# A width-31 depthwise convolution on TensorE, moved from 128x128 block matrices to 64x64 tiles of the array

**Profile.** One profiled execution on the slowest core, in us unless ns is written; L12 is line 12 of the kernel. 1 busy time (PEld: TensorE's weight loads), 2 busy tenths in 40 slices (PEclk: granted clock), 3 DMA queues, 4 the chain that ended last, 5 costly groups with the idle time before them and its releaser, 6 DMA issues.

```text
span 1480.2 us, 28522 instructions; the slowest of 8 cores (1470.1 to 1480.2 us)
## 1 busy us (share of the span) xinstructions
PE 1378.0 (93%) x9196; PEld 698.6 (47%) x9196; DVE 899.7 (61%) x1419; ACT 662.6 (45%) x1163; POOL 328.4 (22%) x833
## 2 busy tenths in 40 slices
PE   2599999999998999999998999998999899999994
PEld 1245556575553455555544444555544344444441
DVE  2287888877677253353347887888766724543345
ACT  3446677567004323323336666766710442223323
POOL 3132231123210222222222322213121122222220
PEclk9899999999999999999999999999999999999997
DMA  9777574559995353453454665443486335553453
GB/s 170 144 81 118 80 108 73 77 87 175 165 216 100 48 72 41 62 75 45 57 115 73 147 124 87 71 68 62 75 146 146 57 55 79 76 79 45 64 77 116
DMA packets 118126, 138.91 MB, mean 94 GB/s; under 512 B 28240, under 2 KB 69216, under 8 KB 117984
## 3 DMA queue, kind: packets, MB, share of 16 engines
q0 software_dynamic: 73664, 99.84, 47.4%
q1 hardware_dynamic: 44320, 37.24, 9.4%
HBM read 213.93 MB, written 12.32 MB: 153 GB/s over the span
## 4 chain that ended last, share of the span: by engine, by line
PE 85%; DVE 5%; DMA 3%; issue 3%; ACT 2%; POOL 1%; SPq 0%; DVEq 0%; ACTq 0%; POOLq 0%
PE psb L372 37%; PE psb L611 23%; PE psb L425 5%; PE psb L585 5%; PE psb L542 4%; PE psb L633 4%; PE psb L532 3%; DVE GT L889 2%; DMA X<-xT 2%; PE psb L476 1%; PE psb L397 1%; DMA WB<-w_in 1%; POOL ST L1239 1%; ACT FT L855 1%; DVE GV L1141 1%
## 5 line engine op out<-in xcount | busy, mean ns | idle before, releaser
L611 PE MATMUL psb<-H,WB 128*128 128x512 bf16 (+1 forms) x1920 | 366.8, 351 | 7.0 <-DVE H L898 4.8
L372 PE MATMUL psb<-H,WB 128*128 128x512 bf16 (+1 forms) x1896 | 356.5, 347 | 2.3 <-DVE US L1005 2.2
L841 ACT ACTIVATE UPB<-psb 128x512 bf16<-128x512 f32 (+1 forms) x240 | 123.3, 532 | 390.4 <-PE psb L611 368.5
L611 PEld LDWEIGHTS psb<-H,WB 128*128 128x128 bf16 x1920 | 173.5, 99 | 197.3 <-issue 21.6
L372 PEld LDWEIGHTS psb<-H,WB 128*128 128x128 bf16 x1896 | 170.3, 98 | 180.6 <-issue 3.3
L929 DVE SCALAR_TENSOR_TENSOR X<-psb,MOD,X 128x512 f32<-128x512 f32 x224 | 164.9, 749 | 102.6 <-PE psb L372 60.6
L1141 DVE SCALAR_TENSOR_TENSOR GV<-psb,PV,FT 128x512 bf16<-128x512 f32 (+1 forms) x120 | 71.8, 664 | 255.2 <-ACT FT L855 255.2
L372 PE MATMUL psb<-GV,WB 128*128 128x512 bf16 (+1 forms) x800 | 148.7, 347 | 0.0
L1198 POOL DMA_DIRECT2D WB<-w_in x104 | 55.4, 534 | 269.6 <-PE psb L372 102.6
L372 PEld LDWEIGHTS psb<-GV,WB 128*128 128x128 bf16 x800 | 71.8, 98 | 75.5
L663 ACT ACTIVATE SQ<-X 128x512 bf16<-128x512 f32 (+1 forms) x104 | 52.1, 547 | 114.4 <-DVE X L929 65.6
(11 more groups left out here) (140 smaller groups left out, 1663.0 us busy)
## 6 DMA issues: line engine op xcount, KB each, us to landing
WB<-w_in POOLq DMA_DIRECT2D x104, 256.0 KB, 5.5
WB<-w_up POOLq DMA_DIRECT2D x96, 256.0 KB, 4.9
X<-xT SPq DMA_DIRECT2D x48, 256.0 KB, 5.9
WB<-w_ada POOLq DMA_DIRECT2D x48, 256.0 KB, 7.4
WB<-w_dn POOLq DMA_DIRECT2D x96, 128.0 KB, 2.9
yT<-X SPq DMA_DIRECT2D x32, 256.0 KB, 2.6
WB<-w_ro POOLq DMA_DIRECT2D x32, 160.0 KB, 4.7
UP<-US SPq DMA_DIRECT2D x64, 64.0 KB, 4.2
```

What stands on the lines that cost most here:

```text
L372: ins = e.matmul(PSB[b][:, 0:ct.cn], lhsT=wt[:, k, :], rhs=rhs(k, ct), start=(k == 0), stop=(k == kc - 1))
L611: ins = e.matmul(PSB[b][:, 0:ct.cn], lhsT=wt[:, k, :], rhs=hr(k, ct), start=(k == 0), stop=(k == 7))
L841: e.activation(out=ct.halo_w(UPB, ub + GF * half + k2, 2), in_=ps(ct, "up", p, c, ct.idx), func=AF.Copy).then_inc(*up_a.up("up", p, c, ct. ...
```

**Timings so far.**

| | before |
|---|---|
| time, median of 3 (lowest to highest) | 1474.71 us (1474.69 to 1475.79) |
| the profiled execution: its time, its span | 1481.78 us, 1480.2 us (cores 1470.1 to 1480.2) |
| busy share: TensorE, VectorE, ScalarE, GpSimd | 93%, 61%, 45%, 22% |
| chain that ended last: TensorE, of it the convolution's line 542 | 85%, 4% |
| GpSimd's tail copy (line 1239) in the same chain | 1% |
| stretch 1010 to 1040 us: TensorE busy, granted clock | 25.17 of 30 us, 0.89 |
| stretch 1040 to 1070 us: TensorE busy, granted clock | 30.00 of 30 us, 1.00 |

**Task.**

```python
# D_MODEL = D_CONF = 1024, D_RNN = 1280, D_FF = 3072, CONF_K = 31
h = _rmsnorm(x, g_norm1) * (1 + scale1) + shift1
conf_v, conf_g, rnn_x, rnn_gate, mg_a, mg_b = split(h @ w_in)
u = conf_v * sigmoid(conf_g)
u, new_conf_buf = _causal_dwconv(conf_buf, u, w_conf_dw, b_conf_dw)   # width 31, each channel alone
u = silu(_layernorm(u, g_conf_ln, b_conf_ln))
y_a = u @ w_conf_out
# y_b: width-4 convolution of rnn_x, gates, a linear scan, @ w_rnn_out
x = x + gate1 * ((sigmoid(mg_a) * y_a + sigmoid(mg_b) * y_b) @ w_out)
# then up projection, width-3 convolution, gelu gate, down projection, final norm
```

**Patch.** A 128x128 matmul of the convolution becomes matmuls in 64x64 tiles of the array: the partitions hold two halves of 64, each with four phases of 16 channels. Four groups are done together, with four banks claimed at the start; two row halves `h` and two groups `j` fill the four tiles. `CW` has half the columns and a ring of 10. Each phase transfer of 32 partitions is split into two of 16. ScalarE, instead of GpSimd, keeps the tails. The order of channels in the vectors and in the rows of the output projection's weights follows on the host, and the statistics' matrix `OB` sums over the new phases.

```diff
-    NWB, NCW = 8, 5
+    NWB, NCW = 8, 10
-    CW = alloc("CW", [128, NCW, NT * 4, 32], BF16)
+    CW = alloc("CW", [128, NCW, NT * 4, 16], BF16)
...
-                    elif what == "cv":
-                        b = bank(conv_a, p, i)
-                        counts.bank[("conv", p, i)] = b
-                        w.wait_ge(*cw_v.at(p, i))
+                    elif what == "cv" and i % 4 == 0:
+                        bc = [bank(conv_a, p, i + g) for g in range(4)]
+                        for g in range(4):
+                            counts.bank[("conv", p, i + g)] = bc[g]
+                            w.wait_ge(*cw_v.at(p, i + g))
...
-                        for a in range(NT):
-                            ins = e.matmul(PSB[b][:, 0:NPH], lhsT=CW[:, i % NCW, 4 * a:4 * a + 4, :], rhs=UP[:, i, a:a + NPH], start=(a == 0), stop=(a == NT - 1))
...
+                        for m in (0, 2):
+                            for c0, cn, o, step in ((0, NPH, 0, 1), (NPH, 2 * NS, NB + NPH, NS))[:2 if p == 0 else 1]:
+                                for a in range(NT):
+                                    for h in range(2):
+                                        for j in range(2):
+                                            g = i + m + j
+                                            ins = e.matmul(PSB[bc[m + h]][64 * j:64 * j + 64, c0:c0 + cn], lhsT=CW[64 * h:64 * h + 64, g % NCW, 4 * a:4 * a + 4, :],
+                                                           rhs=UP[64 * h:64 * h + 64, g, o + step * a:o + step * a + cn], start=(a == 0), stop=(a == NT - 1))
+                                        if a == NT - 1 and c0 + cn == ncol:
+                                            ins.then_inc(*mm.up("conv", p, i + m + h))
...
                     elif what == "cv":
-                        w.wait_ge(*mm.at("conv", p, i))
-                        w.wait_ge(*halo_p.at("uh", p, i // 4))
+                        if i % 4 == 0:
+                            ch = i // 4
+                            w.wait_ge(*u_in[ch].at(p))
+                            tail = UP[:, i:i + 4, NPH:NPH + NB]
+                            if last:
+                                e.activation(out=st("conf_p", 32 * ch, 32).rearrange("p (g n) -> p g n", n=NB), in_=tail, func=AF.Copy, scale=0.5).then_inc(*uh_a.up(p, ch))
+                            else:
+                                e.activation(out=UH[:, i:i + 4, :], in_=tail, func=AF.Copy).then_inc(*uh_a.up(p, ch))
+                            w.wait_ge(*uh_a.at(p, ch))
+                        w.wait_ge(*mm.at("conv", p, i | 1))
...
-                            w.wait_ge(*mm.at("conv", p, i - NCW))
+                            w.wait_ge(*mm.at("conv", p, i - NCW | 1))
...
-                    elif what == "cv" and i % 4 == 0:
-                        keep_u(i // 4)
...
+HS = [(s, h) for s in range(4) for h in range(2)]
...
-                        for s in range(4):
-                            e.dma_start(out=UP[32 * s:32 * s + 32, 4 * i:4 * i + 4, NB:NB + NPH], in_=US[:, i % 2, s, 0:NPH]).then_inc(*u_in[i].up(p))
+                        for s, h in HS:
+                            e.dma_start(out=UP[64 * h + 16 * s:64 * h + 16 * s + 16, 4 * i:4 * i + 4, NB:NB + NPH], in_=US[64 * h:64 * h + 64, i % 2, s, 0:NPH]).then_inc(*u_in[i].up(p))
...
-                        for s in range(4):
-                            e.dma_start(out=V[:, ch, s, 0:ncol], in_=UP[32 * s:32 * s + 32, 4 * ch:4 * ch + 4, 0:ncol]).then_inc(*v_in[ch].up(p))
+                        for s, h in HS:
+                            e.dma_start(out=V[64 * h:64 * h + 64, ch, s, 0:ncol], in_=UP[64 * h + 16 * s:64 * h + 16 * s + 16, 4 * ch:4 * ch + 4, 0:ncol]).then_inc(*v_in[ch].up(p))
```

More of the change, by code:

```diff
@@ L162, in build @@
     IDN = alloc("IDN", [128, 224], BF16)
-    ID64, MASK, OB = IDN[:, 0:64], IDN[:, 64:96], IDN[:, 96:224]
+    ID64, MASK, OB = IDN[:, 0:64], IDN[:, 64:80], IDN[:, 96:224]
     ONES = alloc("ONES", [128, 128], BF16)
@@ L268, in build @@
         norm_v = sig("norm_v")
-        csn_p, mgb_a, old_a = sig("csn_p"), sig("mgb_a"), sig("old_a")
+        csn_p, mgb_a, old_a, uh_a = sig("csn_p"), sig("mgb_a"), sig("old_a"), sig("uh_a")
         def x_ready(w, p, ch, ti, since):
@@ L1009, in dve_program @@
                         if i >= NCW:
-                            w.wait_ge(*mm.at("conv", p, i - NCW))
+                            w.wait_ge(*mm.at("conv", p, i - NCW | 1))
                         w.wait_ge(*idn_in.at())
                         w.wait_ge(*wph_in.at())
-                        e.tensor_tensor(out=CW[:, i % NCW, :, :], in0=MASK.unsqueeze(1).to_broadcast([128, NT * 4, 32]),
-                                        in1=WPH[:, i, :].unsqueeze(2).to_broadcast([128, NT * 4, 32]), op=ALU.mult).then_inc(*cw_v.up(p, i))
+                        e.tensor_tensor(out=CW[:, i % NCW, :, :], in0=MASK.unsqueeze(1).to_broadcast([128, NT * 4, 16]),
+                                        in1=WPH[:, i, :].unsqueeze(2).to_broadcast([128, NT * 4, 16]), op=ALU.mult).then_inc(*cw_v.up(p, i))
                     elif what == "scan":
@@ L1215, in pool_program @@
                     w.wait_ge(*gv_v.at(p - 1, NG - 1, GF - 1, pass_tiles(p - 1)[-1].idx))
-                    w.wait_ge(*halo_p.at("uh", p - 1, 7))
+                    w.wait_ge(*uh_a.at(p - 1, 7))
                     w.wait_ge(*fs_out.at())
@@ L1232, in pool_program @@
                     e.dma_start(out=WPH, in_=dram["w_ph"]).then_inc(*wph_in.up())
[L1234 to L1241, removed]
                 def keep_rx(j):
@@ L1318, in pool_program @@
             w.wait_ge(*hg_v.at("hs", 9))
+            w.wait_ge(*uh_a.at(NPASS - 1, 7))
             e.dma_start(out=dram["st"], in_=ST).then_inc(*st_out.up())
@@ L1348, in sp_program @@
                             o = NB + NPH + NB * NS
-                            for s in range(4):
-                                e.dma_start(out=UP[32 * s:32 * s + 32, 4 * i:4 * i + 4, o:o + 2 * NS], in_=US[:, i % 2, s, NPH:NPH + 2 * NS]).then_inc(*s_in[i].up())
+                            for s, h in HS:
+                                e.dma_start(out=UP[64 * h + 16 * s:64 * h + 16 * s + 16, 4 * i:4 * i + 4, o:o + 2 * NS], in_=US[64 * h:64 * h + 64, i % 2, s, NPH:NPH + 2 * NS]).then_inc(*s_in[i].up())
                     elif what == "ln" and i % 2 == 1:
@@ L1471, in lanes, with lanes_out @@
 def lanes(v):
-    a = np.asarray(v).reshape(8, 32, 4).transpose(1, 0, 2).reshape(32, 32)
-    return np.concatenate([a, a, a, a], axis=0)
+    a = np.asarray(v).reshape(8, 2, 16, 4).transpose(1, 2, 0, 3).reshape(2, 16, 32)
+    return a
+def lanes_out(v):
+    a = np.asarray(v).reshape(8, 2, 16, 2, 2).transpose(4, 2, 0, 3, 1).reshape(2, 1, 16, 32)
+    return np.ascontiguousarray(np.broadcast_to(a, (2, 4, 16, 32))).reshape(128, 32)
 def phases(a):
     b, t, _ = a.shape
-    a = a.reshape(b, t // 4, 4, 8, 32, 4).transpose(2, 4, 3, 5, 1, 0)
+    a = a.reshape(b, t // 4, 4, 8, 2, 16, 4).transpose(4, 2, 5, 3, 6, 1, 0)
     return np.ascontiguousarray(a).reshape(128, 32, (t // 4) * b)
@@ L1486, in unphases, with conv_rows @@
     _, _, n, b = a.shape
-    a = np.asarray(a).reshape(4, 32, 8, 4, n, b).transpose(5, 4, 0, 2, 1, 3)
+    a = np.asarray(a).reshape(2, 4, 16, 8, 4, n, b).transpose(6, 5, 1, 3, 0, 2, 4)
     return np.ascontiguousarray(a).reshape(b, 4 * n, 1024)
+def conv_rows():
+    ch, j, c, m, h = np.meshgrid(np.arange(8), np.arange(2), np.arange(16), np.arange(2), np.arange(2), indexing="ij")
+    return (128 * ch + 64 * h + 4 * c + 2 * m + j).reshape(-1)
 def kernel(x_prompt, x_sample, state_conf_conv, state_rnn_conv, state_rnn_h, state_ffn_conv,
@@ L1504 @@
     put("g1", fm(A(g_norm1)[0], 8)); put("g2", fm(A(g_norm2)[0], 8)); put("gf", fm(A(g_final), 8))
-    put("bcd", lanes(A(b_conf_dw)[0])); put("gln", lanes(A(g_conf_ln)[0])); put("bln", lanes(A(b_conf_ln)[0]))
-    wph = np.zeros((4, 32, 32, NT, 4), f32)
+    put("bcd", lanes_out(A(b_conf_dw)[0])); put("gln", lanes_out(A(g_conf_ln)[0])); put("bln", lanes_out(A(b_conf_ln)[0]))
+    wph = np.zeros((2, 4, 16, 32, NT, 4), f32)
     for s in range(4):
@@ L1511 @@
                 if 0 <= j < KC:
-                    wph[s, :, :, a, r] = lanes(A(w_conf_dw)[0, j])[0:32]
+                    wph[:, s, :, :, a, r] = lanes(A(w_conf_dw)[0, j])
     put("brc", fm(A(b_rnn_conv)[0], 10)); put("wrc", fm(A(w_rnn_conv)[0], 10))
@@ L1520 @@
     idn[64:128, 0:64] = np.eye(64, dtype=f32)
-    for s in range(4):
-        idn[32 * s:32 * s + 32, 64:96] = 0.5 * np.eye(32, dtype=f32)
-        idn[32 * s:32 * s + 32, 96 + 32 * s:128 + 32 * s] = 1.0
+    for s in range(8):
+        idn[16 * s:16 * s + 16, 64:80] = 0.5 * np.eye(16, dtype=f32)
+    ph = np.arange(128) // 16 % 4
+    idn[:, 96:224] = ph[:, None] == ph[None, :]
     W_ada = slab(A(w_ada)[0], 8)
     W_in = slab(A(w_in)[0], 8)
-    W_co = slab(A(w_conf_out)[0], 8)
+    W_co = slab(A(w_conf_out)[0][conv_rows()], 8)
```

**After the run.** The kernel now needs 0.72% more time.

The changed kernel takes 1487.08 us (1486.82 to 1488.24) against 1475.03 us: a ratio of 1.0072, 95% interval 1.0044 to 1.0100. It is slower by about 12 us, where 24 us less was forecast.

A forecast was written before the change was run, and what follows sets the result against it. TensorE was taken to bound the kernel through nearly all of both mixing stages; the terms -32 - 7 + 4 + 11 = -24 us gave 1451 us, range 1437 to 1465.

The forecast's parts named there:

- The matmuls: Convolution: 1,152 wide matmuls at 30 ns and 576 narrow ones, 84 us becoming 52, a gain of 32 us.
- The new wait for V: Output projection: SyncE's 64 issues end late; about 7 us of wait in second pass, 2 in first, 2 of clock.
- Four banks claimed at once: Dense tokens c5, c6 of the convolution: TensorE waits for ScalarE, estimated 2 us a pass.
- The tails: Second pass: without GpSimd's tail copy, ahead of ScalarE and a 4.83 us TensorE wait, 7 us come back.

**Why the prediction was wrong.**

The main cause: each transfer back to `V` was split in two, and SyncE takes about as long to issue a half (579 ns) as it took for a whole (602 ns). 64 issues a pass end after the output projection has begun; TensorE waits, and runs at half clock for a while behind the wait. With these transfers in 32 rows again, and nothing else undone, the kernel took 1470.8 instead of 1487.1 us; with nothing but this split, the kernel before lost about 17 us (1492.65 us in one run, and the same on the first die of another).

Point by point, against the forecast of 24 us less:

- *The matmuls, -32 us.* Right in the difference, by luck: both sides of it were some 13 us too high, and that cancels. The forecast took 84 us before and 52 after. The 84 us, summed from busy time, counted work that overlaps in the pipeline; by starts a token of four groups took 4.86 us in the first pass and 3.95 in the second, 8 x 4.86 + 8 x 3.95 = 70.5 us. After the change it takes 2.72 and 2.10 us, 39 us over both passes, because the narrow matmuls, put at 30 ns, take less: with the second pass's 29 ns for a wide one, 72 wide of the 144 take 2.1 of the 2.72 us, and 0.6 us is left for 72 narrow ones, an estimated 9 ns each.
- *The new wait for V, +11 us.* The right mechanism, too small. It was forecast as 7 us in the second pass, 2 in the first and 2 of clock. Measured on the slowest core: 6.0 us of waiting in the second pass and 5.1 in the first. The stage from the projection's first matmul to the next stage's grew from 41.4 us (383.2 to 424.6) to 48.9 us (386.6 to 435.5) in the first pass and from 36.3 us (1095.2 to 1131.5) to 45.1 us (1091.3 to 1136.4) in the second, 16.3 us in all; what is not waiting is clock. The error was to give the first pass slack: its 64 issues ran from 344.3 to 388.5 us and did not fit either. In the second pass two of its figures were off and nearly cancel: the projection began 4 us earlier than in the kernel before, and the last transfer landed 2.07 us after its issue began where some 5 were counted.
- *Four banks claimed at once, +4 us.* The term whose size failed most, and its 2 us a pass rested on no row of the trace. TensorE waited 9.0 us in the first pass and 4.8 us in the second for ScalarE before the convolution's matmuls, 13.8 us. The forecast looked only at two tokens that follow each other closely, but with this claim a token waits until ScalarE has emptied what all four banks held before, gate tiles and projections too. With banks claimed by pairs, which leaves 0.6 and 2.7 us of these waits on its slowest core, the kernel fell by 8.1 us; with the transfers put right besides, it took 1461.2 us.
- *The tails, -7 us.* This failed: there was nothing to win. The forecast wanted to win back a wait of 4.83 us of TensorE for ScalarE, which itself waited for GpSimd's copy of the tails. That wait stands in one core of one execution, whose own time was 1481.78 us; the other seven cores show no such wait in their second pass, and the timed runs of 1474.7 to 1475.8 us are some 6 us or more shorter than that execution, which is more than the wait.
- *Not foreseen.* In the first pass TensorE had gaps of 6.3 us in the middle of the convolution, before narrow matmuls, that no semaphore ended, and the granted clock was 0.66, 0.96 and 0.87 in the three windows from 300 to 330 us, at most about 5 us if each missing share counts as time. With 64 narrow matmuls in place of 576, on the kernel with both repairs, the gaps fell from 5.9 to 8.9 us over the cores to at most 2.5 us and the time by 6 to 8 us, of which an estimated 4 to 5 us (512 matmuls at 9 ns) are the work left out. Why short matmuls leave such gaps stays open.

Sum with the measured terms: -32 + 16.3 + 13.8 + 6.3 + 5 = +9.4 us, against a measured 12; the rest of some 3 us is not explained.

So the saving was real, and was given back in three places around it. The forecast named two of them, and sized one from the second pass and the other from two tokens; it also counted on a wait that the timed runs do not have.

**What to carry to other kernels.**

Count issues, not bytes, on a queue that is nearly busy: 32 transfers of 64 KB took 23.58 of the 34.7 us from the first issue to the projection, and 64 of half the size took 40.87 us. When one engine's work between two waits is halved, ask for every buffer it claims whether the engine that empties it keeps up; claim late and few. A wait seen on one core of one execution is not yet a gain: look for it on the other cores, and compare that execution's own time with the timed runs.

**What the runs showed of the hardware.**

A transfer of 32 or 36 KB took 579 ns of SyncE's queue (median), one of 64 or 72 KB 602 ns, and even those of 4 KB, which bring the sample columns into `UP`, took 580 ns: in these forms the issue costs nearly the same whatever it moves.

In 64x64 tiles, wide matmuls (256 columns) start every 29 ns, taking the four tiles together; a token of 72 wide and 72 narrow ones (32 columns) took 2.72 us, 19 ns each on average, which leaves an estimated 9 ns for a narrow one. The Trainium skill, "TensorEngine Tiling (Array Packing)", says that 64x64 gives four independent tiles; a token of 72 wide matmuls in 2.10 us, 29 ns each against about 110 ns for a full-array one (3.95 us for 36), agrees.

Behind waits of 4 to 6 us TensorE worked at half clock for a while. From 1099.12 us, behind the second pass's waits, 12 matmuls of 512 columns took 5.25 us, 0.44 us each, where 48 in the kernel before took 10.52 us, 0.22 us each; in the first pass the granted clock from 390 to 400 us was 0.66, and a wait of 5.1 us lengthened the stage by 7.5 us.
